# Two score maps of an attention unit as one burst in the two row halves of TensorE

**Trace summary.** One profiled execution on the slowest core, in us unless ns is written; L12 is line 12 of the kernel. 1 busy time (PEld: TensorE's weight loads), 2 busy tenths in 40 slices (PEclk: granted clock), 3 DMA queues, 4 the chain that ended last, 5 costly groups with the idle time before them and its releaser, 6 DMA issues.

```text
span 1346.3 us, 18059 instructions
## 1 busy us (share of the span) xinstructions
PE 1281.0 (95%) x7793; PEld 751.6 (56%) x7793; DVE 492.5 (37%) x982; ACT 313.0 (23%) x506; POOL 74.1 (6%) x59
## 2 busy tenths in 40 slices
PE   6999999999999999999989999989999999998997
PEld 5889996444444444344368899954444444444432
DVE  6967674121112111121189676742111211111111
ACT  5556542101001100000155555321100010000001
POOL 1410003000000000000024000120000000000000
PEclk9999998999999999999989999989999999999999
DMA  8543549999999999999935335699999999999995
GB/s 247 200 175 126 188 180 402 428 427 427 428 426 427 427 427 427 428 428 425 410 129 188 125 126 188 254 416 427 427 428 427 428 427 426 427 427 427 428 423 233
DMA packets 67017, 465.67 MB, mean 346 GB/s; under 512 B 11090, under 2 KB 12148, under 8 KB 39284
## 3 DMA queue, kind: packets, MB, share of 16 engines
q1 hardware_dynamic: 66000, 464.15, 83.8%
q10 hardware_dynamic: 932, 0.28, 0.1%
HBM read 463.37 MB, written 1.05 MB: 345 GB/s over the span
## 4 chain that ended last, share of the span: by engine, by line
PE 77%; DMA 19%; DVE 2%; issue 1%; ACT 0%; DVEq 0%; POOL 0%; SPq 0%; ACTq 0%
PE ps L1578 35%; DMA ring<-in_w_exp_gate_dram 8%; PE ps L1313 8%; PE ps L1327 8%; DMA ring<-in_w_exp_up_dram 8%; PE ps L1329 8%; PE ps L1328 8%; PE ps L1675 3%; DMA vq<-in_w_exp_gate_dram 2%; PE ps L1648 2%; PE ps L1635 1%; DMA ring<-in_w_in_dram 1%; PE ps L1471 1%; PE ps L1408 1%; PE ps L1553 0%
## 5 line engine op out<-in xcount | busy, mean ns | idle before, releaser
L1578 PE MATMUL ps<-ring,qkd 128*64 128x512 f32 x1216 | 346.6, 602 | 15.3 <-DMA ring<-in_w_exp_gate_dram 7.2
L1578 PEld LDWEIGHTS ps<-ring,qkd 128*64 128x64 f32 x1216 | 110.2, 138 | 161.0 <-issue 160.7
L1327 PE MATMUL ps<-ring_split 128*128 128x256 f32 (+1 forms) x448 | 153.6, 343 | 3.1 <-DVE ring_split L843 2.7
L1578 PE MATMUL ps<-ring,qkT 128*64 128x512 f32 x512 | 155.8, 595 | 0.0
L1329 PE MATMUL ps<-ring_split 128*128 128x256 f32 (+1 forms) x448 | 148.1, 331 | 0.0
L1328 PE MATMUL ps<-ring_split 128*128 128x256 f32 (+1 forms) x448 | 148.0, 330 | 0.0
L828 DVE TENSOR_TENSOR ring_split<-ring,ring_split 128x2048 fp32r<-128x2048 f32 (+1 forms) x62 | 127.7, 2083 | 7.1 <-ACT ring_split L607 7.1
L1201 DVE SCALAR_TENSOR_TENSOR qkT_split<-ps,slot_gate,qkd_split 128x512 fp32r<-128x512 f32 x64 | 48.1, 751 | 207.9 <-ACT qkd_split L735 207.9
L1167 DVE TENSOR_TENSOR pick<-slot_no,place 128x128 bf16<-128x128 f32 x64 | 15.8, 288 | 253.1 <-PE ps L1313 253.0
L607 ACT ACTIVATE ring_split<-ring 128x2048 fp32r<-128x2048 f32 (+1 forms) x60 | 106.1, 1794 | 6.1 <-DMA ring<-in_w_in_dram 6.1
L1183 DVE SCALAR_TENSOR_TENSOR qkT<-ps,slot_rstd,qkT 128x512 f32<-128x512 f32 x32 | 36.2, 1130 | 193.5 <-PE ps L1578 193.5
(11 more groups left out here) (261 smaller groups left out, 1803.3 us busy)
## 6 DMA issues: line engine op xcount, KB each, us to landing
ring<-in_w_exp_down_dram SPq DMA_DIRECT2D x40, 2048.0 KB, 30.9
ring<-in_w_exp_gate_dram SPq DMA_DIRECT2D x38, 2048.0 KB, 25.9
ring<-in_w_exp_up_dram SPq DMA_DIRECT2D x38, 2048.0 KB, 32.7
ring<-in_w_in_dram SPq DMA_DIRECT2D x19, 2048.0 KB, 8.9
qkT<-in_w_exp_gate_dram SPq DMA_DIRECT2D x8, 2048.0 KB, 27.2
vq<-in_w_exp_up_dram SPq DMA_DIRECT2D x8, 2048.0 KB, 24.4
gT<-in_w_exp_up_dram SPq DMA_DIRECT2D x6, 2048.0 KB, 22.2
xr_hT<-in_w_exp_up_dram SPq DMA_DIRECT2D x6, 2048.0 KB, 27.3
```

The costliest lines, as they stand in the source:

```text
L1327: mm(out_ap, a_hi, b_hi, start=(i == 0), stop=False)
L1578: last = mm(ps[half, bank, :], a[:, half], b[e], start=(i == 0), stop=(i == len(parts) - 1))
```

**Timings so far.**

| | before |
|---|---|
| time, median of 3 runs | 1347.88 us (1347.8 to 1349.76) |
| profiled execution, its own time | 1348.07 us |
| its span | 1346.3 us |
| TensorE busy | 1281.0 us, 95% |
| VectorE busy | 492.5 us, 37% |
| ScalarE busy | 313.0 us, 23% |
| TensorE's share of the chain that ended last | 77% |
| DMA's share of it | 19% |

**Computes.**

```python
qa = partial_rotary(rms_norm(split_heads(qa, 2 * DIFF_HEADS), q_norm_diff_g[l]), cos, sin)   # 8 heads of 64
ka = partial_rotary(rms_norm(split_heads(ka, 2 * DIFF_HEADS), k_norm_diff_g[l]), cos, sin)
oa = causal_block_attention(qa, ka, jnp.concatenate([va, va], axis=1))
oa = oa[:, :DIFF_HEADS] - lam * oa[:, DIFF_HEADS:]          # unit u: maps u and u + 4
oa = rms_norm(oa, subln_g[l]) * (1.0 - lambda_init)
ya = merge_heads(oa) @ w_diff_out[l]
...
x = x + (g_a * ya + g_f * yf) @ w_o[l]                      # gates: sigmoid of a projection
```

**Change tried.** The columns of the differential queries and keys are laid out so that the two maps of a unit come to lie in the two row halves of one transposed block. Both maps are issued together: those of unit 0 ahead of the first gate tile, those of unit u behind the gate tile of step 2u. The first of the output products is reordered: its eight products with the high parts of the heads come first, and the wait for the low parts stands behind them.

```diff
                         if j < 2:
-                            dst = qk_diff[:, j, t, :]
+                            dst = qk_diff[:, j, t, :].rearrange("p (b a d) -> p a b d", a=2, b=DIFF)
+                            src = src.rearrange("p (a b d) -> p a b d", a=2, b=DIFF)
...
                     for j in (2 * b, 2 * b + 1):
-                        last = group3(ps[:, bank, T * (j % 2):T * (j % 2 + 1)],
-                                      list(zip(chunk(DIFF_OUT + i, slice(P * j, P * (j + 1)), by_f), heads)))
+                        ws = chunk(DIFF_OUT + i, slice(P * j, P * (j + 1)), by_f)
+                        y = ps[:, bank, T * (j % 2):T * (j % 2 + 1)]
+                        if (i, j) == (0, 0):
+                            for c in range(KF):
+                                if c % 2 == 0:
+                                    pe.wait_ge(head_hi_ready, l * 4 + c // 2 + 1)
+                                mm(y, ws[c][0], heads[c][0], start=(c == 0), stop=False)
+                                mm(y, ws[c][1], heads[c][0], start=False, stop=False)
+                            for c in range(KF):
+                                if c % 2 == 0:
+                                    pe.wait_ge(head_lo_ready, l * 4 + c // 2 + 1)
+                                mm(y, ws[c][0], heads[c][1], start=False, stop=(c == KF - 1))
+                            continue
+                        last = group3(y, list(zip(ws, heads)))
...
+                def scores_of_two(u):
+
+                    if u:
+                        pe.wait_ge(max_ready, l * MAPS + 2 * u)
+                    both_maps = [(dT[HD * a:HD * (a + 1), u, 0, :], dT[HD * a:HD * (a + 1), u, 1, :]) for a in range(2)]
+                    for a, (q, k) in enumerate(both_maps):
+                        group(ps[:, 2 + a, 0:P], [(q[:, 0:P], k[:, 0:P])])
+                    for a, (q, k) in enumerate(both_maps):
+                        group(ps[:, 2 + a, P:3 * P], [(q[:, P:T], k)]).then_inc(s_psum, 1)
+
                 for s in range(MAPS + 3):
+                    if s == 0:
+                        scores_of_two(0)
                     if s < MAPS:
-                        if s < 2 * DIFF:
-                            m = s // 2 + DIFF * (s % 2)
-                            half = slice(HD * (m % 2), HD * (m % 2 + 1))
-                            q, k = dT[half, m // 2, 0, :], dT[half, m // 2, 1, :]
-                        else:
+                        if s >= 2 * DIFF:
...
                                ).then_inc(gz_psum, 1)
+                        if 2 <= s < 2 * DIFF and s % 2 == 0:
+                            scores_of_two(s // 2)
...
                         split_done(DIFF_OUT, QUARTERS)
-                        pe.wait_ge(head_lo_ready, l * 4 + 2)
                         branch(0, 0)
```

More of the change, by code:

```diff
@@ L1431, in _ @@
                 for s in range(MAPS + 3):
+                    if s == 0:
+                        scores_of_two(0)
                     if s < MAPS:
-                        if s < 2 * DIFF:
-                            m = s // 2 + DIFF * (s % 2)
-                            half = slice(HD * (m % 2), HD * (m % 2 + 1))
-                            q, k = dT[half, m // 2, 0, :], dT[half, m // 2, 1, :]
-                        else:
+                        if s >= 2 * DIFF:
                             q, k = fT[0:AUG, s - 2 * DIFF, 0, :], fT[0:AUG, s - 2 * DIFF, 1, :]
-                        if s >= 2:
@@ L1440, in _ @@
                             pe.wait_ge(max_ready, l * MAPS + s - 1)
[L1441 to L1444, removed]
+                            if s == 2 * DIFF:
+                                pe.wait_ge(fT_sb, l * FOX + FOX)
+                            group(ps[:, 2 + s % 2, 0:P], [(q[:, 0:P], k[:, 0:P])])
@@ L1446, in _ @@
+                            group(ps[:, 2 + s % 2, P:3 * P], [(q[:, P:T], k)]).then_inc(s_psum, 1)
                         n = 6 + s // 4
```

**Outcome.** New time over old: 0.9951, so close to no change.

| | before | after |
|---|---|---|
| time, median | 1348.56 us (1347.8 to 1350.35, 5 runs) | 1342.39 us (1339.69 to 1345.17, 5 runs) |
| ratio, 95% interval | | 0.9951 (0.9933 to 0.9969) |
| profiled execution, its own time | 1348.07 us | 1339.69 us |
| its span | 1346.3 us | 1337.8 us |
| TensorE busy | 1281.0 us, 95% | 1272.7 us, 95% |

The ratio times 1348.56 us puts the gain between 4.2 and 9.0 us. The profiled execution is the quickest of the five after the change, so the 8.5 us between the two spans are more than a typical run gains.

The account below looks back on a forecast made before the run. The prediction took TensorE to bind in each layer's differential attention. From 1347.9 us it took 6.0 for the score maps and 2.4 for the output products, and added 3.6 for a new wait: 1343.1 us, range 1339 to 1347.5.

Parts of the forecast that it names:

- the new wait: Before the fifth gate product, TensorE waits for VectorE's split weights because unit 1's maps come later: 1.8 us a layer, 3.6 us.
- the overlap: In the score maps, the row halves run at once: 8.3 us in all if full; part expected, 6.0 us.
- Where the kernel is bound: In each layer's differential attention, TensorE's chain of waits has no gap, so TensorE time saved there should reach the end.
- Entering and leaving the half-height form: At the score maps, about 0.19 + 0.19 us a map; paid once for two maps, saving 0.38 us a unit, 3.0 us.
- The output products ahead of the wait for the low parts: At the output products, eight needing only high parts fill most of a 1.8 us wait: 1.2 us a layer, 2.4 us.
- The strongest way to slower: In the attention, no overlap (3.0 us saved), low parts still bind, 3.6 us wait, late transposes 4 us: 1352 us; slower 0.06.

**Why the prediction was right.**

The forecast was 1343.1 us and faster; 1342.39 us was measured, 0.5% below the 1348.56 us of before. The main cause is that TensorE's chain through the attention became shorter, in two places and by about as much in each. First, the two score maps of a unit now run at once in the two row halves of TensorE: the eight products of a unit take 0.86 us, where the same burst with both maps in one row half takes 1.50 us, and with that alone undone the kernel took 1346.37 us (ratio 0.9985 to before, against 0.9951). By the traces the burst saves 7.5 us where the new wait for VectorE is taken away; 5.3 us of it are lost to that wait, and 2.3 us are left. Second, the reordered output products fill the wait for the low parts of the heads, which brought 2.1 us by the traces; this reorder without the burst took 1344.69 us (ratio 0.9978), and the burst without it 1346.86 us (0.9994, no gain clear of noise). The sum came so near partly by luck: two of its terms, the overlap and the price of the new wait, were too small, in opposite directions.

- Where the kernel is bound: the prediction took TensorE's chain through the attention as gapless, so that a gain there reaches the end. That held. Cut each layer's chain from the first score map to the first full-height map (all differential maps) and from there to the transposes behind the first two output tiles (the heads). Against before, these stretches of both layers together gained by the trace 2.0 us with both maps in one row half, 9.7 us with the new wait taken away, 0.6 us with the burst alone and 2.5 us with the reorder alone. Each figure lies within the interval of the timed gain (0.3 to 3.9, 7.1 to 11.1, -0.9 to 2.7, 1.6 to 4.4 us). For the change itself it is 4.4 us, within 4.2 to 9.0.
- Entering and leaving the half-height form (products on 64 rows) was put at 0.19 + 0.19 us, paid once for two maps. That held. In the first layer of the kernel before, the first gate product behind a half-height map took 0.31 us, while behind the full-height map it took no longer than any other (start us, us, what):

```profile
126.15 0.66 PE ps L1313 x4
126.81 0.12 PE ps L1327
```

  After the change the first gate product behind the first burst takes 0.32 us and those behind it 0.12, so the price is paid once for the two maps. The Trainium skill, page "TensorEngine Tiling (Array Packing)", section "Key Properties", says that a change of tiling mode drains TensorE. This trace agrees as far as one can see from outside: where nothing else held TensorE up, the extra 0.2 us stands where the form changes. With both maps in one row half, a burst and two gate products take 1.50 + 0.32 + 0.12 = 1.94 us; with the form paid twice they took 2 x (0.85 + 0.31) = 2.32 us. That is 0.38 us a unit, as forecast.
- The overlap was mis-sized, and this is the step that failed. The prediction expected that the passes of one map follow one another and so only part of it comes, 6.0 us for all scores. The rows give almost full overlap: 0.86 us for two maps where one took 0.85. Two maps and two gate products behind them took 2 x (0.85 + 0.31) = 2.32 us and take 0.86 + 0.32 + 0.12 = 1.30 us, 1.02 a unit and 8.2 us in all. Without the new wait the stretch from the first score map to the first full-height one was 3.60 and 3.94 us shorter than before, 7.5 us together. The Trainium skill, page "TensorE: Matmul & The Clock Gate", section "Part 3: Packing small matmuls — row/col tiling", says that products at different tile positions run at the same time; the 0.86 against 1.50 us agree.
- The new wait was foreseen with its cause, since the burst hands the maps of the second unit to VectorE one gate tile later, and with almost its length, 1.8 us a layer (measured 1.65 and 1.7). Its price was still too small. With the wait taken away by an earlier split of a quarter of the weights and a later wait for the last quarter, the stretches that hold the differential maps shortened by 3.3 and 1.9 us, 5.3 us instead of 3.6, and the kernel took 1337.86 us (1337.74 to 1339.27, against 1339.69 to 1345.17 with the wait). Most of what was missing is the clock in the first layer. The view by windows of the kernel after the change, around that wait in the first layer (us, then busy us of each engine with its instructions, granted clock, DMA share, GB/s):

```profile
98.00:104.40 6.40, 6.40 (x54) 5.86 (x53) 3.97 (x10) 3.27 (x7) 0.00 (x0) 1.00 0.01 4
104.40:107.00 2.60, 0.73 (x6) 0.37 (x4) 2.60 (x3) 0.00 (x0) 0.00 (x0) 1.00 0.47 138
107.70:111.20 3.50, 3.50 (x19) 3.50 (x19) 0.34 (x2) 3.13 (x7) 0.00 (x0) 0.51 1.04 401
111.40:115.00 3.60, 3.60 (x32) 3.17 (x31) 2.31 (x9) 1.36 (x7) 0.00 (x0) 1.00 0.02 6
```

  TensorE was busy for 0.73 of 2.60 us at a granted clock of 1.00, then fully busy at 0.51, which is the level of 1.2 GHz, and then at 1.00 again. Fifteen products between 107.95 and 111.15 us took 0.21 us each instead of 0.12, which is about 1.4 us.
- The output products ahead of the wait for the low parts were put at 1.2 us a layer. Alone they gave 1.25 and 1.26 us. In the change the stretch with the heads is 1.0 and 1.1 us shorter. The 0.2 us that is missing in each layer stands at the gate tile behind the first full-height map, whose first product takes 0.36 and 0.34 us: in the first layer it started at 124.94 us, just behind the end of a VectorE split that began at 123.65 and took 1.22 us, and TensorE waits for that split ahead of this tile. The traces of all six kernels agree, in both layers: in the three with maps in both row halves the split ends 0.1 us or less ahead of that product, which takes 0.34 to 0.36 us; in the other three it ends 0.5 us or more ahead, and the product takes 0.12 us. No run moved that split by itself.
- The strongest way to slower, halves that do not overlap and a VectorE late for each probability transpose, did not come: the transposes waited 0.2 us once. (The terms that the prediction gives for it add up to 1352.5 us, not 1352.)

What stays open: in the profiled executions the stretches account for 4.4 of the 8.5 us, while the medians lie 6.2 us apart. The rest stands outside the attention, where the traces of the six kernels scatter by some us, and no run here assigns it to the change.

**What to carry to other kernels.**

In this kernel two half-height maps cost the time of one when they lay in different row halves and were issued back to back (0.86 us); in the same half they cost 1.50 us. Lay the data out so that products which belong together meet in different halves, and count the entry and exit of the form once a burst. When issuing work later in a burst, look at which other work of the consuming engine now comes late: here a wait of 1.7 us a layer ate a good part of the gain, and a quarter of a split moved into idle time, with the wait for the last quarter set later, gave it back.

**What the runs showed of the hardware that was not expected.**

- Behind a gap of TensorE the granted clock fell to 0.50 or 0.51 in some places and stayed at 1.00 in others of about the same length. In the first layer after the change, TensorE was busy for 0.73 of 2.60 us and then ran for about 3.2 us at 0.51. In the second layer of the same execution the view by windows (us, then busy us of each engine with its instructions, granted clock, DMA share, GB/s) shows such a gap and no fall:

```profile
768.00:770.30 2.30, 0.69 (x5) 0.31 (x3) 2.30 (x3) 0.00 (x0) 0.00 (x0) 1.00 0.36 106
770.40:773.40 3.00, 3.00 (x24) 2.88 (x24) 0.97 (x3) 1.92 (x7) 0.00 (x0) 1.00 1.04 387
```

  Behind the wait of 1.8 us for the heads the clock stayed at 1.00 in both layers of the kernel before. What decides is not shown.
- With the gap gone the timed runs lay within 1.5 us (1337.74 to 1339.27, 5 runs); after the change as it is they lay within 5.5 us (1339.69 to 1345.17, 5 runs). A fall of the clock in some executions would look like that, but only one execution of each was profiled, so it is not shown. The kernel with the reordered output products alone has neither this wait nor more than 0.2 us of the wait for the heads, and its 12 runs still spread over 5.2 us: the spread does not come from these waits alone.
- By the medians the two parts of the change add up to less than both together: the burst alone gave a ratio of 0.9994, the order of the output products alone 0.9978, both 0.9951. The intervals (0.998 to 1.0007, 0.9967 to 0.9988, 0.9933 to 0.9969) leave room for plain adding, so more is not shown. In the profiled execution of the burst alone, the wait for the heads of the second layer was followed by 2.9 us at a granted clock of 0.50, and the stretch from the first full-height map to the transposes behind the first two output tiles took 1.2 us more than in the first layer.
